# Gate and up projections of a feed-forward block by one level of Strassen's scheme, on one NeuronCore

## The chip, the cores and the metric

One core of one Trainium2 chip. The metric is the device time of one execution in microseconds; the kernel before takes 1882.98 us, the median of three runs.

## The reference, cut to what matters

One step of a hybrid decoder layer for 1024 prompt tokens and 8 sample tokens, 1032 in all, at width 1024: norm, input projection, retention and attention branches, output projection and residual, and then, where the change is,

```python
hn = _rms_norm(x, norm_ffn[l])
gate, up = jnp.split(hn @ w_gate_up[l], 2, axis=-1)
x = x + (jax.nn.silu(gate) * up) @ w_down[l]
```

with `D_FF = 2816`, so `w_gate_up` is 1024 x 5632 and `w_down` 2816 x 1024. A last norm gives the output. All is float32.

## The kernel before

Everything is transposed: a row block is 128 features on the partitions by 1032 tokens. A weight matrix comes in tiles of 128 output columns; the work on one tile is a *unit*. Each float32 operand is split into a high part, rounded to the matmul's format (F32R), and a low part, the remainder; a product is high x high + high x low + low x high.

`unit` (L621) is TensorE's work for a tile: for each of `kt` = 8 (down: 8, 7, 7) row blocks, three part pairs, three pieces of 344 tokens, so 72 (or 63) matmuls into one of two accumulators, `unit_ps[j % 2]`, three banks each. Two more banks, `task_banks`, serve small tasks.

```python
for part, (w, x) in enumerate(((0, hi), (0, lo), (1, hi))):
    for n in range(PIECES):
        mm = pe.matmul(unit_ps[s][:, n, 0:PIECE], w_part[:, slot, w, k0 + k, :],
                       x[:, k, n * PIECE:(n + 1) * PIECE],
```

The order of the work is written out by hand, one instruction list per engine, tied by semaphores. SP (`load`, L432) loads tile n + 1's 512 KB of weights into `w_raw` when tile n - 1 has been split. POOL (`split`, L570) makes the high (L578) and low (L580) parts in `w_part`, two slots. DVE takes a finished unit out of PSUM (`scaled`, L1362, times 1/rms) and so frees it; ACT does activations.

The stages around the change: the output projection, 8 units (U_OUT), whose result DVE adds to x (L1781; x comes back from memory into `temp`, two buffers, two tiles ahead), scales by the norm's gain (L1783) and splits (L1785) into `a_hi` and `a_lo`, while ACT squares (L1324) and DVE adds the squares up (L1790). The norm's sum over partitions is four small matmuls (`norm_sum`, L655, run at L662) inside the first gate unit; ACT takes roots (`norm_root`, L986), DVE the reciprocal (`norm_factor`, L1372). The feed-forward stage goes over the hidden features in chunks of 8, 7 and 7 blocks (L950): a gate unit and an up unit per block, DVE scales both (L1366), ACT does silu (L1330), DVE multiplies (L1806) and splits (L1809, L1811) into `b_hi`, `b_lo`; then 8 down units over the chunk, added to `wide` (L1817). So 44 gate and up units and 24 down units. In the retention stage, two F32R matmuls of 256 columns at a time are at L741.

## Time and profile before

| | |
|---|---|
| runs | 1882.72, 1882.98, 1883.71 us |
| profiled execution, span | 1883.9 us |
| TensorE busy | 1827.1 us, 97% |
| POOL, DVE, ACT busy | 39%, 36%, 16% |
| mean granted TensorE clock | 0.993 |

The profile is of one execution; its span is the time from the first instruction to the last, and the profiled execution has no time of its own beside it. It stands 0.9 us above the median of the runs. An engine's busy time leaves out register, branch, semaphore and DMA-issuing instructions. PE is TensorE's matmul side.

### The profile page before, as it was taken

How to read it: one execution, taken by the hardware profiler on the slowest of the kernel's cores; microseconds unless marked ns; L12 is line 12 of the kernel's file. 1: busy time of each engine (PE TensorE's matmuls, PEld its weight loads, DVE VectorE, ACT ScalarE, POOL GpSimd, SP SyncE). 2: the span in 40 equal slices, each digit the busy share in tenths (PEclk: the TensorE clock that was granted, in tenths of full speed). 3: DMA queues.
4: the chain of work that ended last, by engine and by line, in shares of the span. 5: the costliest groups of instructions: out<-in, count | busy, mean ns of one | idle time of the engine just before them, and what ended most of it. 6: DMA issues, size and time to landing. Idle time of an engine off the chain costs nothing.

```text
span 1883.9 us, 27979 instructions
## 1 busy us (share of the span) xinstructions
PE 1827.1 (97%) x11690; PEld 1784.5 (95%) x11690; DVE 682.1 (36%) x708; ACT 305.5 (16%) x598; POOL 738.4 (39%) x298
## 2 busy tenths in 40 slices
PE   7999999999999999999978999999999999999997
PEld 6989898989999999999977999999999999999997
DVE  4244444341222223134368663333113331133313
ACT  5011111100311055364002011000000000000002
POOL 3424333324333333333437444444444444444440
PEclk9999999999999999999989999999999999999999
DMA  6212121224222253437434211111111111111112
GB/s 250 67 52 67 47 67 47 79 71 157 91 70 95 84 179 88 153 117 203 124 104 135 89 58 54 45 45 45 45 45 45 52 43 50 45 45 45 42 47 101
DMA packets 187119, 154.85 MB, mean 82 GB/s; under 512 B 7065, under 2 KB 170897, under 8 KB 187065
## 3 DMA queue, kind: packets, MB, share of 16 engines
q1 hardware_dynamic: 155072, 100.87, 17.6%
q10 hardware_dynamic: 31993, 53.20, 8.4%
q8 instruction: 41, 0.67, 0.1%
q14 instruction: 13, 0.11, 0.0%
HBM read 116.14 MB, written 37.91 MB: 82 GB/s over the span
## 4 chain that ended last, share of the span: by engine, by line
PE 87%; DVE 6%; issue 2%; POOL 1%; ACT 1%; DMA 1%; ACTq 0%; DVEq 0%; POOLq 0%; SPq 0%
PE unit_ps L636 78%; PE task_banks L820 2%; PE task_banks L797 1%; DMA parts<-att_rows 1%; PE task_banks L807 1%; PE task_banks L724 1%; DVE o_tok L1497 1%; POOL b_lo L603 1%; PE task_banks L747 1%; PE task_banks L731 1%; PE task_banks L733 1%; DVE stats L1482 1%; DVE s_vparts L1431 1%; DVE s_otok L1497 1%; PE task_banks L782 0%
## 5 line engine op out<-in xcount | busy, mean ns | idle before, releaser
L636 PE MATMUL unit_ps<-a_hi,w_part 128*128 128x344 f32 x5280 | 1037.4, 325 | 6.8 <-DVE a_lo L1390 3.7
L636 PEld LDWEIGHTS unit_ps<-a_hi,w_part 128*128 128x128 f32 x5280 | 859.6, 189 | 17.2 <-issue 11.6
L578 POOL TENSOR_TENSOR w_part<-w_raw,consts 128x1024 fp32r<-128x1024 f32 (+1 forms) x142 | 337.3, 2375 | 1065.5 <-PE unit_ps L636 1051.4
L636 PE MATMUL unit_ps<-a_lo,w_part 128*128 128x344 f32 x2640 | 560.5, 321 | 0.0
L636 PEld LDWEIGHTS unit_ps<-a_lo,w_part 128*128 128x128 f32 x2640 | 446.7, 189 | 0.0
L580 POOL TENSOR_TENSOR w_part<-w_raw,w_part 128x1024 fp32r<-128x1024 f32 (+1 forms) x142 | 371.0, 2612 | 11.2
L636 PE MATMUL unit_ps<-b_hi,w_part 128*128 128x344 f32 x1440 | 267.5, 320 | 3.5 <-DVE b_lo L1766 3.4
L636 PEld LDWEIGHTS unit_ps<-b_hi,w_part 128*128 128x128 f32 x1440 | 233.9, 188 | 4.4 <-DVE b_lo L1766 3.9
L1366 DVE TENSOR_TENSOR temp<-unit_ps,rstd 128x1032 f32<-128x1032 f32 x44 | 54.2, 1232 | 306.7 <-PE unit_ps L636 306.5
L636 PE MATMUL unit_ps<-b_lo,w_part 128*128 128x344 f32 x720 | 152.4, 320 | 0.0
L1366 DVE TENSOR_TENSOR stage<-unit_ps,rstd 128x1032 f32<-128x1032 f32 x42 | 51.8, 1232 | 225.7 <-PE unit_ps L636 225.7
L1330 ACT ACTIVATE temp<-temp 128x1032 f32<-128x1032 f32 x22 | 23.5, 1070 | 617.0 <-DVE temp L1366 617.0
L636 PEld LDWEIGHTS unit_ps<-b_lo,w_part 128*128 128x128 f32 x720 | 121.4, 189 | 0.0
L1817 DVE TENSOR_TENSOR wide<-unit_ps,wide 128x1032 f32 x24 | 29.6, 1233 | 202.2 <-PE unit_ps L636 202.2
L1809 DVE CAST b_hi<-temp 128x1032 f32 x22 | 58.5, 2657 | 3.1
L1573 DVE COPY probs_t<-task_banks 128x512 f32<-128x512 f32 (+1 forms) x36 | 24.4, 677 | 86.1 <-PE task_banks L807 86.1
L1165 ACT ACTIVATE probs<-probs,o_ext 128x128 f32<-128x128 f32 (+1 forms) x96 | 42.2, 441 | 62.9 <-DVE o_ext L1570 62.8
L1806 DVE TENSOR_TENSOR temp<-temp 128x1032 f32<-128x1032 f32 x22 | 47.2, 2147 | 2.7
L1070 ACT ACTIVATE stage<-stage 128x1032 f32<-128x1032 f32 x24 | 25.6, 1068 | 114.6 <-DVE stage L1366 114.5
L1568 DVE TENSOR_TENSOR probs<-task_banks,bias 128x512 f32<-128x512 f32 (+1 forms) x36 | 24.2, 671 | 38.5 <-PE task_banks L797 38.5
L820 PEld LDWEIGHTS task_banks<-att_v,probs_t 128*128 128x128 f32 x280 | 33.5, 191 | 0.0
L820 PE MATMUL task_banks<-att_v,probs_t 128*128 (+1 forms) x280 | 33.2, 271 | 0.0
(188 smaller groups left out, 1083.9 us busy)
## 6 DMA issues: line engine op xcount, KB each, us to landing
w_raw<-in_w_in SPq DMA_DIRECT2D x58, 512.0 KB, 3.7
w_raw<-in_w_gate_up SPq DMA_DIRECT2D x44, 512.0 KB, 3.7
att_spill<-stage ACTq DMA_DIRECT2D x18, 516.0 KB, 2.7
att_in<-att_spill ACTq DMA_DIRECT2D x3, 3072.0 KB, 11.3
gate_spill<-stage ACTq DMA_DIRECT2D x16, 516.0 KB, 3.6
w_raw<-in_w_down SPq DMA_DIRECT2D x16, 448.0 KB, 3.7
x_spill<-wide SPq DMA_DIRECT2D x1, 4128.0 KB, 15.1
gate_r<-gate_spill SPq DMA_DIRECT2D x8, 516.0 KB, 5.1
```

Of the source, the lines that this page charges most:

```text
L578: pool.tensor_tensor(part[:, 0], raw, one, ALU.mult).then_inc(w_high, 1)
L580: pool.tensor_tensor(part[:, 1], raw, part[:, 0].bitcast(F32), ALU.subtract).then_inc(w_split, 1)
L636: mm = pe.matmul(unit_ps[s][:, n, 0:PIECE], w_part[:, slot, w, k0 + k, :], x[:, k, n * PIECE:(n + 1) * PIECE], start=(k == 0 and part == 0 ...
L820: mm = pe.matmul(ps[:, at:at + HD], probs_t[:, buf, e, blk, :], v, start=(x == 0), stop=(x == len(blocks) - 1))
L1070: act.activation(stage[:, j % 2, :], stage[:, j % 2, :], func).then_inc(silu_done, 1)
L1165: ins = act.activation(s, s, ACT.Exp, bias=o[:, HD + 1:HD + 2], accum_out=o[:, HD:HD + 1])
L1366: ins = dve.tensor_tensor(pieces(dst), ps, pieces(rstd[:]), ALU.mult)
L1497: ins = dve.tensor_scalar(o, o, moments[0:r, n, 0:1], spread[0:r, n:n + 1], ALU.subtract, ALU.mult)
L1573: empty(dve.tensor_copy(probs_t[:, buf, e].rearrange("p x t -> p (x t)")[:, 0:n * keys], ps), 2 + e)
L1806: step(dve.tensor_tensor(temp[:, 2, :], temp[:, 0, :], temp[:, 1, :], ALU.mult))
L1809: step(dve.tensor_copy(hi, temp[:, 2, :]))
L1817: dve.tensor_tensor(x, ps, x, ALU.add).then_inc(unit_free[j], 1)
```

## The change

Gate and up are now made two tiles (256 columns) at a time, a *half-pair* for gate (x = 0) and one for up (x = 1), 11 of each. The 1024 x 256 weights are a 2 x 2 matrix of blocks (4 row blocks x 128 columns), the activations too (4 row blocks x 516 tokens); seven products of half-size operands, with sums of blocks, take the place of eight. A product is 4 row blocks x 3 part pairs x 2 pieces of 258 tokens. The sums of activation blocks are made once, in `wide`, which takes the residual's place, so the residual x2 is stored and loaded back, and x has one buffer in `temp`. The differences of weight blocks are made for each half-pair on POOL (`mix`); high parts move from POOL to ACT (`part`), low parts stay on POOL (`low`). The four accumulators of two banks are shared: products 0, 2 and 4 accumulate in one, with copies (`snapshot`, ACT) in between; 1 and 5 use another; 3 and 6 a third; DVE adds accumulator and copy (`combine`). The hidden features h go to memory, and the down projection follows all gate and up work: rows of h are loaded back and split by ACT and DVE. The weight buffers raw_a (gate) and raw_b (up) hold one half-pair each, the slots of split parts one part per product. From the diff:

```diff
+U_DOWN = U_OUT + 8
 FF_CHUNKS = (8, 7, 7)
+U_FINAL = U_DOWN + 8 * len(FF_CHUNKS)
+
+HALF, QUAD, KH = TOKENS // 2, TOKENS // 4, KT // 2
+PAIRS_FF = D_FF // (2 * P)
+PRODUCTS, SNAPS, COMBOS = 7, 4, 4
...
+        pair_ps = [ctx.enter_context(nc.psum_tensor(f"pair_ps{g}", [P, 2, 512], F32)) for g in range(4)]
+        z_ps, q_ps, r_ps = (pair_ps[0], pair_ps[2]), pair_ps[1], pair_ps[3]
...
+        def source(s, raw):
+
+            return (raw[:, 0:KH, 0:P], raw[:, KH:KT, 0:P], mixed[:, 1], mixed[:, 0], mixed[:, 2], mixed[:, 3],
+                    raw[:, KH:KT, P:2 * P])[s]
+
+        MIXED_BEFORE = (0, 0, 2, 1, 3, 4, 0)
...
+            def pair_load(x, raw, t):
+
+                sp.dma_start(raw[:], w_gu[:, :, ds(t * 2 * P + x * D_FF, 2 * P)]).then_inc(pair_loaded[x], 16)
...
+            x_load(0)
+            for m in range(KT):
+                if m + 2 < KT:
+                    load(Place(U_OUT), m + 2, KT, w_out[:, :, (m + 2) * P:(m + 3) * P])
+                elif m + 2 == KT:
+
+                    sp.wait_ge(w_split, U_DOWN)
+                    pair_load(0, raw_a, 0)
+
+                sp.wait_ge(unit_free[m % 2], Place(U_OUT).half(m) + 1)
+                sp.dma_start(x2_spill[m], temp[:, 0, :]).then_inc(x2_stored, 16)
+                if m + 1 < KT:
+                    sp.wait_ge(x2_stored, 16 * (m + 1))
+                    sp.wait_ge(squared, CHUNKS + 2 + m)
+                    sp.wait_ge(a_raw, m + 1)
+                    x_load(m + 1)
+
+            sp.wait_ge(unit_done, U_DOWN)
+            pair_load(1, raw_b, 0)
+
+            def h_store(t):
+
+                sp.wait_ge(h_done, t * 2 + 2)
+                sp.dma_start(h_spill[ds(t * 2, 2)].rearrange("f p t -> p f t"), h_out[:]).then_inc(h_stored, 16)
+
+            with sp.Fori(0, PAIRS_FF - 1) as t:
+
+                sp.wait_ge(part_split, t * (2 * PRODUCTS) + PRODUCTS)
+                pair_load(0, raw_a, t + 1)
+                h_store(t)
+                sp.wait_ge(part_split, t * (2 * PRODUCTS) + 2 * PRODUCTS)
+                pair_load(1, raw_b, t + 1)
+
+            def down_load(c, m):
+
...
+            last = PRODUCTS * (2 * PAIRS_FF - 1)
+            sp.wait_ge(part_split, last)
+            for m in range(2):
+                down_load(0, m)
+
+            sp.wait_ge(h_stored, 16 * (PAIRS_FF - 1))
+            sp.wait_ge(product_done, last + 5)
+            for k in range(KH):
+                row_load(0, k)
+            sp.wait_ge(product_done, last + 6)
+            for k in range(KH, KT):
+                row_load(0, k)
+            h_store(PAIRS_FF - 1)
+            for m in range(2, 4):
+                down_load(0, m)
+
+            sp.wait_ge(product_done, last + PRODUCTS)
+            sp.wait_ge(x2_stored, 16 * KT)
+            for k in range(2):
+                sp.dma_start(wide[:, KH * k:KH * (k + 1), :], x2_spill[KH * k:KH * (k + 1)].rearrange("k p t -> p k t"))\
+                  .then_inc(x2_back[k], 16)
+
+            sp.wait_ge(combined, COMBOS * 2 * PAIRS_FF)
...
+            def low(t, x, s, raw):
+
+                pool.wait_ge(part_high, t * (2 * PRODUCTS) + (PRODUCTS * x + s + 1))
+                pool.tensor_tensor(part_slot(s)[:, 1], source(s, raw), part_slot(s)[:, 0].bitcast(F32), ALU.subtract).then_inc(part_split, 1)
...
+                b11, b12 = raw[:, 0:KH, 0:P], raw[:, 0:KH, P:2 * P]
+                b21, b22 = raw[:, KH:KT, 0:P], raw[:, KH:KT, P:2 * P]
+                pool.wait_ge(pair_loaded[x], t * 16 + 16)
+                if begun is not None:
+                    low(t, x, 0, raw)
+                    low(t, x, 1, raw)
+                    pool.wait_ge(unit_done, begun)
+                mix(t, x, 0, b12, b11)
+                mixed_by(t, x, 0)
+                mix(t, x, 1, b22, mixed[:, 0])
+                if begun is None:
+                    low(t, x, 0, raw)
+                    low(t, x, 1, raw)
+                low(t, x, 2, raw)
+                mix(t, x, 2, b22, b12)
+                low(t, x, 3, raw)
+                mixed_by(t, x, 1)
+                mix(t, x, 3, b21, mixed[:, 1])
+                low(t, x, 4, raw)
+                low(t, x, 5, raw)
+                low(t, x, 6, raw)
+
+            pair_weights(0, 0, raw_a, U_DOWN)
+            pair_weights(0, 1, raw_b)
+            with pool.Fori(0, PAIRS_FF - 1) as t:
+                pair_weights(t + 1, 0, raw_a)
+                pair_weights(t + 1, 1, raw_b)
+            for j in range(2):
+
+                pool.wait_ge(product_done, PRODUCTS * (2 * PAIRS_FF - 1) + 2 * j + 2)
+                split(Place(U_DOWN), j, FF_CHUNKS[0])
...
+            def product(t, x, s, ready=None):
+
+                ps = (z_ps[x], q_ps, z_ps[x], r_ps, z_ps[x], q_ps, r_ps)[s]
+                more = s in (2, 4, 6)
+                pe.wait_ge(part_split, t * (2 * PRODUCTS) + (PRODUCTS * x + s + 1))
+                for k in range(KH):
+                    if ready:
+                        pe.wait_ge(ready[0], ready[1] + k * ready[2])
+                    hi, lo = moving(s, k)
+                    for part, (w, a) in enumerate(((0, hi), (0, lo), (1, hi))):
+                        for n in range(2):
+                            mm = pe.matmul(ps[:, n, 0:QUAD], part_slot(s)[:, w, k, :], a[:, n * QUAD:(n + 1) * QUAD],
+                                           start=(k == 0 and part == 0 and not more), stop=(k == KH - 1 and part == 2),
+                                           skip_group_check=more)
+                mm.then_inc(product_done, 1)
...
+                product(t, x, 0, ready=(a_ready, 2 * KT + 1, 1) if first_pair else None)
+                if first_pair:
+                    pe.wait_ge(unit_free[1], U_DOWN // 2)
+                else:
+                    combos_by(t, x, -1)
+                product(t, x, 1, ready=(a_ready, 2 * KT + KH + 1, 1) if first_pair else None)
+                snaps_by(t, x, 1)
+                product(t, x, 2, ready=(s_ready, 1, 3) if first_pair else None)
+                if not first_pair:
+                    combos_by(t, x, 0)
+                product(t, x, 3, ready=(s_ready, 2, 3) if first_pair else None)
+                snaps_by(t, x, 2)
+                product(t, x, 4, ready=(s_ready, 3, 3) if first_pair else None)
+                if first_pair:
+                    for j in range(2):
+                        norm_sum(j)
+                combos_by(t, x, 1)
+                product(t, x, 5)
+                if first_pair:
+                    for j in range(2, 4):
+                        norm_sum(j)
+                    pe.wait_ge(s_ready, 3 * KH + 1)
+                snaps_by(t, x, 3)
+                product(t, x, 6)
+
+            pair(0, 0, True)
+            pair(0, 1, True)
+            with pe.Fori(0, PAIRS_FF - 1) as t:
+                for x in range(2):
+                    pair(t + 1, x)
+
...
+            def twin(kt, hi, lo):
+
+                for j in range(2):
+                    pe.wait_ge(w_split, U_DOWN + j + 1)
+                pe.wait_ge(combined, COMBOS * (2 * PAIRS_FF - 1) + 3)
+                for k in range(kt):
+                    pe.wait_ge(h_ready, k + 1)
...
+            def part(t, x, s, free=True):
+
+                raw = (raw_a, raw_b)[x]
+                act.wait_ge(pair_loaded[x], t * 16 + 16)
+                if free:
+                    act.wait_ge(product_done, t * (2 * PRODUCTS) + (PRODUCTS * (x - 1) + s + 1))
+                if MIXED_BEFORE[s]:
+                    act.wait_ge(mixed_ready, t * 8 + (4 * x + MIXED_BEFORE[s]))
+                act.activation(part_slot(s)[:, 0], source(s, raw), ACT.Copy).then_inc(part_high, 1)
...
+            def snapshot(t, x, i):
+
+                s = (0, 2, 3, 4)[i]
+                act.wait_ge(product_done, t * (2 * PRODUCTS) + (PRODUCTS * x + s + 1))
+                ps = r_ps if i == 2 else z_ps[x]
+                act.activation(halves(snap[:, i, :]), ps[:, :, 0:QUAD], ACT.Copy).then_inc(snap_done, 1)
...
+            act.wait_ge(unit_done, U_DOWN - 1)
+            part(0, 0, 0, False)
+            part(0, 0, 1, False)
+            row_high(KT - 1)
+            snapshot(0, 0, 0)
+            part(0, 0, 2, False)
+            sums_high(KH - 1)
+            part(0, 0, 3, False)
+            square(KT - 1)
+            part(0, 0, 4, False)
+            act.activation(s4_hi[:], wide[:, KH:KT, first], ACT.Copy).then_inc(s_high, 1)
+            snapshot(0, 0, 1)
+            part(0, 0, 5, False)
+            part(0, 0, 6, False)
+            for s in range(3):
+                part(0, 1, s)
+            snapshot(0, 0, 2)
+            part(0, 1, 3)
+            snapshot(0, 0, 3)
+            part(0, 1, 4)
             norm_root(Place(T_NORM2))
+            part(0, 1, 5)
+            part(0, 1, 6)
+
+            def silu(t):
+
+                for j in range(2):
+                    act.wait_ge(gate_ready, t * 2 + (j + 1))
+                    act.activation(temp[:, j, :], temp[:, j, :], ACT.Silu).then_inc(gate_silu, 1)
+
+            def pair_steps(t, x, following):
+
+                snapshot(t, x, 0)
+                if following:
+                    part(*following, 0)
+                    part(*following, 1)
+                if x == 1:
+                    silu(t)
+                snapshot(t, x, 1)
+                if following:
+                    part(*following, 2)
+                snapshot(t, x, 2)
+                if following:
+                    part(*following, 3)
+                snapshot(t, x, 3)
+                if following:
+                    for s in range(4, PRODUCTS):
+                        part(*following, s)
+
+            with act.Fori(0, PAIRS_FF - 1) as t:
+                pair_steps(t, 1, (t + 1, 0))
+                pair_steps(t + 1, 0, (t + 1, 1))
+            pair_steps(PAIRS_FF - 1, 1, None)
...
+            for m in range(KT):
+                k = m - KH
+                ps = take(Place(U_OUT), m)
+                dve.wait_ge(x_back, 16 * (m + 1))
+                x2 = temp[:, 0, :]
+                dve.tensor_tensor(pieces(x2), ps, pieces(x2), ALU.add).then_inc(unit_free[m % 2], 1)
+                dve.wait_ge(unit_free[m % 2], Place(U_OUT).half(m) + 1)
+                dve.tensor_scalar(wide[:, m, :], x2, gains[:, 1, m:m + 1], None, ALU.mult).then_inc(a_raw, 1)
...
+                a11, a12 = wide[:, k, first], wide[:, m, first]
+                a21, a22 = wide[:, k, second], wide[:, m, second]
+                dve.wait_ge(a_ready, 2 * KT + m + 1)
+                step(dve.tensor_tensor(a22, a21, a22, ALU.add))
+                step.settle()
+                step(dve.tensor_tensor(a21, a11, a21, ALU.subtract))
+                step.settle()
+                step(dve.tensor_tensor(a11, a22, a11, ALU.subtract))
+                step.settle()
+                dve.tensor_tensor(a12, a12, a11, ALU.subtract).then_inc(s_raw, 1)
+                if m < KT - 1:
+                    add_square(m)
+                dve.wait_ge(s_raw, k + 1)
+                dve.wait_ge(s_high, 3 * k + 1)
+                part_low(s_lo[:, k, first], a11, s2_hi[:, k, :], s_ready)
+                dve.wait_ge(s_high, 3 * k + 2)
+                part_low(s_lo[:, m, second], a22, a_hi[:, k, second], s_ready)
+                dve.wait_ge(s_high, 3 * k + 3)
+                part_low(s_lo[:, k, second], a21, a_lo[:, k, second], s_ready)
+            add_square(KT - 1)
+            dve.wait_ge(s_high, 3 * KH + 1)
+            part_low(s_lo[:, KH:KT, first], wide[:, KH:KT, first], s4_hi[:], s_ready)
+            dve.wait_ge(x2_stored, 16 * KT)
+            dve.wait_ge(summed, KT + 1)
...
+            def combine(t, x, n, out):
+
+                s, i = ((1, 0), (4, 2), (5, 3), (6, 1))[n]
+                ps = (q_ps, z_ps[x], q_ps, r_ps)[n]
+                b, h = ((0, first), (1, second), (0, second), (1, first))[n]
+                dve.wait_ge(product_done, t * (2 * PRODUCTS) + (PRODUCTS * x + s + 1))
+                dve.wait_ge(snap_done, t * (2 * SNAPS) + (SNAPS * x + (SNAPS if n == 1 else i + 1)))
+                dve.tensor_tensor(halves(out[:, b, h]), ps[:, :, 0:QUAD], halves(snap[:, i, :]), ALU.add).then_inc(combined, 1)
+
+            def gate_pair(t, start=False):
+
+                if not start:
+                    dve.wait_ge(h_done, t * 2)
+                for n in range(COMBOS):
+                    combine(t, 0, n, temp)
+                if start:
+                    norm_factor(T_END)
+                    dve.wait_ge(rstd_ready, 1)
+                dve.wait_ge(combined, t * (2 * COMBOS) + COMBOS)
...
+                    dve.tensor_tensor(temp[:, j, :], temp[:, j, :], rstd[:], ALU.mult).then_inc(gate_ready, 1)
+
...
+                for n in range(COMBOS):
+                    combine(t, 1, n, h_out)
+                dve.wait_ge(combined, t * (2 * COMBOS) + 2 * COMBOS)
+                for j in range(2):
+                    step(dve.tensor_tensor(h_out[:, j, :], h_out[:, j, :], rstd[:], ALU.mult))
+                step.settle()
+                for j in range(2):
+                    dve.wait_ge(gate_silu, t * 2 + (j + 1))
+                    dve.tensor_tensor(h_out[:, j, :], h_out[:, j, :], temp[:, j, :], ALU.mult).then_inc(h_done, 1)
+
+            gate_pair(0, True)
+            up_pair(0)
+            with dve.Fori(0, PAIRS_FF - 1) as t:
+                step.enter(t, 2)
+                gate_pair(t + 1)
+                dve.wait_ge(h_stored, t * 16 + 16)
+                up_pair(t + 1)
+                step.leave(PAIRS_FF - 1)
```

## Rows read from the trace of the kernel before

**Rows 1.** The profile page: its head and the busy time of each engine

```profile
span 1883.9 us, 27979 instructions
...
PE 1827.1 (97%) x11690; PEld 1784.5 (95%) x11690; DVE 682.1 (36%) x708; ACT 305.5 (16%) x598; POOL 738.4 (39%) x298
```

**Rows 2.** The page: the chain that ended last, by engine and by line

```profile
PE 87%; DVE 6%; issue 2%; POOL 1%; ACT 1%; DMA 1%; ACTq 0%; DVEq 0%; POOLq 0%; SPq 0%
PE unit_ps L636 78%; PE task_banks L820 2%; PE task_banks L797 1%; DMA parts<-att_rows 1%; PE task_banks L807 1%; PE task_banks L724 1%; DVE o_tok L1497 1%; POOL b_lo L603 1%; PE task_banks L747 1%; PE task_banks L731 1%; PE task_banks L733 1%; DVE stats L1482 1%; DVE s_vparts L1431 1%; DVE s_otok L1497 1%; PE task_banks L782 0%
```

**Rows 3.** Windows: length, busy us (xcount) of each engine, granted clock, DMA share, GB/s

```profile
1126.20:1216.80 90.60, 90.60 (x576) 90.60 (x575) 38.62 (x22) 10.39 (x9) 41.66 (x16) 1.00 0.16 46
1300.00:1400.00 100.00, 100.00 (x636) 100.00 (x635) 12.79 (x11) 1.07 (x1) 41.92 (x18) 1.00 0.16 48
```

**Rows 4.** Timeline of PE at 121 us: start us, us from there to end

```profile
121.73 0.41 PE L741 MATMUL task_banks<-s_vparts,s_kparts 72*128 72x256 f32 x2
121.97 0.63 PE L636 MATMUL unit_ps<-a_hi,w_part 128*128 128x344 f32 x3
```

**Rows 5.** Groups of POOL by shape: busy us, mean ns of one | idle before

```profile
L580 POOL TENSOR_TENSOR w_part<-w_raw,w_part 128x1024 fp32r<-128x1024 f32 x126 | 335.4, 2662 | 9.9
L578 POOL TENSOR_TENSOR w_part<-w_raw,consts 128x1024 fp32r<-128x1024 f32 x126 | 303.3, 2407 | 974.7 <-PE unit_ps L636 960.6 <-DMA w_raw<-in_w_in 14.1
...
L578 POOL TENSOR_TENSOR w_part<-w_raw,consts 128x896 fp32r<-128x896 f32 x16 | 34.0, 2123 | 90.8 <-PE unit_ps L636 90.8
```

**Rows 6.** Groups of ACT by shape, whole run

```profile
L1318 ACT ACTIVATE b_hi<-wide 128x1032 fp32r<-128x1032 f32 x8 | 8.5, 1067 | 57.4 <-DVE wide L1757 57.4
...
L1127 ACT ACTIVATE att_v<-task_banks 128x512 f32<-128x512 f32 x12 | 7.0, 599 | 9.4 <-PE task_banks L782 9.4
```

**Rows 7.** Groups of DVE by shape, whole run

```profile
L1806 DVE TENSOR_TENSOR temp<-temp 128x1032 f32<-128x1032 f32 x22 | 47.2, 2147 | 2.7
...
L1811 DVE TENSOR_TENSOR b_lo<-temp,b_hi 128x1032 f32 x22 | 27.1, 1234 | 2.7
...
L1568 DVE TENSOR_TENSOR probs<-task_banks,bias 128x512 f32<-128x512 f32 x34 | 23.3, 686 | 37.3 <-PE task_banks L797 37.3
...
L1783 DVE TENSOR_SCALAR a_hi<-wide,gains x8 | 11.6, 1454 | 1.3 <-DVE wide L1781 1.3
...
L1376 DVE RECIPROCAL rstd<-rstd 128x1032 f32<-128x1032 f32 x1 | 6.6, 6602 | 6.9 <-ACT rstd L991 6.9
```

**Rows 8.** DMA issues, whole run: KB each, median us from issue to landing

```profile
w_raw<-in_w_gate_up SPq DMA_DIRECT2D x44, 512.0 KB, 3.7
...
x_spill<-wide SPq DMA_DIRECT2D x1, 4128.0 KB, 15.1
...
s_state<-in_state_ret ACTq DMA_DIRECT2D x4, 1024.0 KB, 5.7
out_s_ret<-s_state ACTq DMA_DIRECT2D x4, 1024.0 KB, 4.5
```

**Rows 9.** DMA issues from 1050 to 1110 us, x and weight loads in pairs

```profile
temp<-x_spill SPq DMA_DIRECT2D x4, 516.0 KB, 3.3
w_raw<-in_w_out SPq DMA_DIRECT2D x3, 512.0 KB, 4.9
```

**Rows 10.** Windows around idle stretches of PE, columns as in rows 3

```profile
995.00:1010.00 15.00, 9.75 (x58) 8.73 (x57) 13.73 (x9) 4.26 (x4) 11.25 (x4) 1.00 0.39 121
...
330.00:333.00 3.00, 3.00 (x14) 2.94 (x13) 1.01 (x2) 0.00 (x0) 0.00 (x0) 0.50 0.59 175
...
965.00:970.00 5.00, 0.21 (x1) 0.21 (x2) 4.97 (x3) 0.00 (x0) 4.86 (x2) 0.50 0.01 4
970.00:975.00 5.00, 5.00 (x20) 4.94 (x20) 2.88 (x4) 0.00 (x0) 1.97 (x1) 0.50 0.33 97
975.00:980.00 5.00, 5.00 (x35) 4.97 (x35) 3.53 (x6) 0.00 (x0) 0.00 (x0) 0.99 0.04 11
```

**Rows 11.** Groups of PE from 1110 to 1120 us: the sum of the norm

```profile
L662 PE MATMUL task_banks<-temp,consts 128*128 128x258 f32 x6 | 1.9, 398 | 1.9 <-DVE temp L1790 1.9
```

271 lines of the change are left out of this document (170 added, 101 removed).

## The prediction

> **What bounds the kernel now.** I read the page's head first: TensorE (PE) is busy 97% of a 1883.9 us span, no other engine over 39% [rows 1]. That alone could be an engine waiting while its records overlap, so the chain of waits comes next: 87% of it is PE, and one line, the matmul of `unit`, has 78% [rows 2]. The windows of the feed-forward stage settle it: 636 matmuls in 100 us, at full clock, with no idle time, while in the gate and up windows DVE is busy 43%, ACT 11% and POOL 46%, and in the down window less [rows 3]. One 128x344 matmul is worth 100/636 = 157.2 ns. Prices of matmuls come from such spacing, not from the length of a record, since they overlap. Four units, which are gate and up of 128 columns twice, take 90.6/2 = 45.3 us [rows 3]. So work taken from PE counts in full, as long as PE is still fed. The others have slack, but they feed PE through semaphores, and the new order decides whether that slack is in the right place.
>
> **The matmuls.** Gate and up: 44 units of 8x3x3 = 72, 3168 matmuls of 344 columns, 498.0 us. After: 22 half-pairs (11 gate, 11 up) of 7 products of 4x3x2 = 24, 3696 matmuls of 258 columns. No row shows a stream of these; the nearest is the split-float pair of 256 columns in the retention stage: two of them take 0.24 us, from the first's start to the start of the matmul behind them, 120 ns each, with a weight load before each as here [rows 4]. From 256 to 344 columns the price rises 37 ns, so 258 cost 120.8. 3696 x 120.8 = 446.5 us: **-51.5 us**. A product lasts 2.90 us, a half-pair 20.3, one turn of the new loop (gate and up of 256 columns) 40.6 against 45.3 before. Bounds: 120 ns (-54.5) and 157.2, which is a rival. The Trainium skill has a rule against this change: "TensorE: Matmul & The Clock Gate", back-to-back issue gap, gives streams with weight loads 81 ns at 128 columns and 131 at 512; between them, as an estimate, 258 columns would cost 0.90 of 344, and the stage would grow by 25 us. The trace has 0.77, and the sum goes by the trace. The down projection keeps its 1584 matmuls: 0.
>
> **POOL and ACT, per half-pair.** POOL: 7 low parts and 4 differences of 512 elements. 1024 cost 2.41 and 896 2.12 us, so 512 cost 1.27: 14 us, or 17.7 if all are slowed as the mean low part of now is (2.66) [rows 5]. Under 20.3, so not a bound by amount. ACT: 7 high parts and 4 snapshots at 0.60 [rows 6], 6.6 us. DVE: 4 combinations at 0.69, then for a gate two full-width multiplications, for an up four; one costs 1.23 us alone, 2.15 beside POOL [rows 7]. All hidden by amount. Order is another matter.
>
> **The wait that the loop adds.** SP's turn t is: load the next gate weights (raw_a), wait for h of this pair (`h_store`), store it, then load the next up weights (raw_b). So raw_b is asked for only when DVE has finished the up pair, after its last product; its buffer has been free since some 2 us into that up pair. Take 0 as the end of the up pair's last product, which is where PE begins the next gate pair.
> - DVE: latency 0.2, last combination 0.7, two multiplications (one beside POOL's last low part) 2.15 + 1.23, two more 1.23 each. h is done at 6.8.
> - SP issues the store at 6.9, raw_b at 7.4. The same shape alone (1024 KB in rows of 1 KB, the state load) lands in 5.7; a 1024 KB store takes 4.5 [rows 8]. A 512 KB load issued right behind a 516 KB one lands in 4.9, not 3.7 [rows 8, 9], so 1.2 us for each half megabyte in front: 7.4 + 5.7 + 2.3 = 15.4. Bounds: 12.5 if the store doesn't delay it and nothing slows DVE (h done at 6.2); 18.1 if POOL slows all four of DVE's.
> - ACT's list is fixed: snapshot 0, high parts 0 and 1 **of the next half-pair**, snapshot 1. Its parts wait for raw_b, so snapshot 1 stands behind a DMA that it doesn't need: 15.4 + 2 x 0.6 + 0.6 + 0.1 = 17.3.
> - PE may not accumulate product 4 into that bank before snapshot 1. It would begin product 4 at 4 x 2.90 = 11.6: **5.7 us idle in every turn**. Bounds 2.8 and 8.4.
> - Behind it nothing more is late: POOL splits the up parts from 15.4 to about 30 and needs only product-by-product lead; the up pair begins near 28 and wants its first part then. In the up pair ACT's parts need raw_a, issued right behind raw_b (lands near 19), so that half is covered.
> - The clock. From 965 to 970 us PE is idle and the granted clock is 0.50, that is 1.2 GHz; it stays there until 975: 20 matmuls in 5 us, then 35 in the next 5, so 15 missing at 157 ns, 2.4 us. Another return, from 330 to 333, has 14 at 0.50 where 19 fit, 0.8 us [rows 10]. I take 1.8 us per stall, between them and nearer to the longer idle. The Trainium skill, "TensorE: Matmul & The Clock Gate", HAM oscillation, warns of a loop that waits for a DMA in each turn and pays the clock's fall each time; the two stretches agree, and without the falls the loop would cost 18 us less.
> - 10 turns x (5.7 + 1.8) = **+75 us**, bounds 28 and 108 (with 2.4 of clock). Break-even for the loop alone is 4.7 per turn.
>
> **The start.** Before, the stage began with 1.9 us of waiting for the norm's sum [rows 11]. Now the last output unit is followed by: add 1.23, gain 1.45, ACT high 1.07, DVE low 1.23, four half-width sums, three ACT highs, then low parts [rows 6, 7]. With DVE some 2 us behind (its work per unit is now about 10 us of 11.3 alone, more beside POOL), product 0 waits 2.0, product 1 0.2, product 2 3.2, product 3 1.8 (a part that POOL splits late), product 4 0.1: it begins at 18.9, not 11.6, **7.3**. Product 5 waits for a combination behind the 2064-element low part: **1**, the norm's small matmuls 0.8. The third norm sum waits for ACT's root, which stands behind five high parts of the next half-pair, and those behind six POOL operations (22.2 + 6 x 1.27 = 29.9); a high part (0.6) and the root with what it loads (two instructions, up to 1.9 by rows 6) end at 32.4, PE idle since 25.7, **6.7**, and a slow clock 1.8. Then the reciprocal, 6.6 us [rows 7], and two multiplications hold silu, and with it snapshot 1 of the first up pair: **2**. Sum 19.6 less the old 1.9: **+17.7**, bounds 8 and 26. The single buffer for x (a store of at most 4.5 and a load of 3.3 [rows 8, 9], partly beside 4.7 of work) fits in a unit's 11.3: 0; cover gone, it would cost its excess over 11.3.
>
> **The end of the loop.** The down stage reads h back from memory. Most rows land before PE stops, but DVE splits them only after its up tail: 6.8 + 1.23 + 0.1 = 8.1 us idle, 1.8 of clock: **+9.9**, bounds 7 and 16. Then PE needs a row per 18 x 157 = 2.8 us and DVE makes one in 1.23 to 2.15: covered. Residual reload, rows of later chunks and the weights queued between them are some 11 MB on SP's queue, at the 3.7 us per MB of the 4128 KB spill (15.1) [rows 8] 40 us, under the 22 + 68 us that the first chunk's matmuls last: 0.
>
> **Sum.** -51.5 + 17.7 + 75 + 9.9 = +51.1. The profiled execution's span is 1883.9, 0.9 above the median of the runs (1883.0); span 1935, so **1934 us**.
>
> **Rivals.**
> - **The load comes sooner, no clock loss.** raw_b isn't held by the store, 2.8 us idle per turn, clock whole in most: -51.5 + 17.7 + 28 + 9.9 = +4, 1887 us. For it: from 995 to 1010 us PE was idle for 5.3 of 15 us, in several gaps, and the clock stayed at 1.00 [rows 10]; against it: the same queue, where the later of two lands 1.2 us later than alone [rows 9].
> - **Not slower.** If raw_b lands by 9.6 in the gate pair, product 4 finds its snapshot and the loop costs nothing: -51.5 + 17.7 + 9.9 = -24, 1859 us. It decides at that point, 9.6; for it, that buffer and queue are free long before and my reading of who waits could have one link too many; against it, DVE's tail takes 6.2 us at least and the load alone 5.7.
> - **Weight loads set the pace.** A 258-column matmul still takes 157.2 ns: 581.0 us, +83.0 instead of -51.5. Four products then last 15.1, so a turn's idle is 2.2 and the clock holds: 22 instead of 75. 1934 + 134.5 - 53 = 2015 us. Against it: rows 4. The Trainium skill's rule on the issue gap, above, points this way.
> - **The change doesn't cut the work:** excluded by the loops, 22 x 7 x 24.
>
> **Chances.** Forecast (5 to 8 us idle per turn): 0.70, its own range 1908 to 1972. Sooner load: 0.13. Not slower: 0.12. Weight loads: 0.05. 0.2% (3.8 us) is about what can be told from no change. Faster: 0.12 and a quarter of the second case, 0.15; same 0.04; slower 0.81. The range from 1882 to 1972 leaves out the third and fourth cases and a little of the others.
>
> **What would show it.** Right: ten PE gaps of 5 to 6 us, each 11.6 us into a gate pair, ended by ACT's snapshot, itself after a high part released by the raw_b DMA; PE clock dips in each; 258-column starts 121 ns apart; a gap of 6 to 7 us in the first pair ended by the root; one near 8 us at the down stage. Wrong: an unbroken PE in the loop, or spacing near 157 ns.

## The result, and the profile after

The changed kernel takes 1936.4 us (median of four runs, 1935.3 to 1938.0), the kernel before 1883.4 beside it: ratio 1.0284, 95% interval 1.0270 to 1.0298. It is 53 us slower; 1934 was predicted, with a range of 1882 to 1972.

The page of the changed kernel: its head, the busy time of each engine, the chain that ended last.

```profile
span 1934.5 us, 29775 instructions
...
PE 1803.9 (93%) x12218; PEld 1757.4 (91%) x12218; DVE 716.3 (37%) x803; ACT 496.6 (26%) x895; POOL 849.5 (44%) x452
...
PE 72%; DVE 10%; DMA 6%; issue 6%; ACT 2%; POOL 2%; ACTq 0%; SPq 0%; DVEq 0%; POOLq 0%
PE unit_ps L819 46%; PE pair_ps L1144 17%; DMA raw_b<-in_w_gate_up 4%; PE task_banks L1002 1%; PE task_banks L979 1%; DMA parts<-att_rows 1%; DVE h_out L2199 1%; PE task_banks L989 1%; PE task_banks L906 1%; DVE h_out L2203 1%; POOL b_lo L741 1%; PE task_banks L929 1%; PE task_banks L913 1%; PE task_banks L915 1%; DMA kv_b<-sample_rows 1%
```

TensorE (PE) has 23 us less busy time than before, although there are 528 more matmuls, and a span 51 us longer. It is busy for 93% of it instead of 97 [rows 1], and its share of the chain fell from 87 to 72%; DVE has 10 and DMA 6, of which 4 are a load, the one of `raw_b` [rows 2].

Windows of the changed kernel, columns as in rows 3: from the end of the last output-projection unit to the last Strassen matmul, from there to the end of the last down unit, and one turn of the loop.

```profile
1104.30:1647.10 542.80, 473.55 (x3705) 469.68 (x3704) 190.53 (x166) 197.88 (x299) 339.49 (x246) 0.92 0.21 66
1647.10:1912.70 265.60, 254.01 (x1585) 253.51 (x1584) 71.83 (x50) 21.41 (x21) 107.83 (x44) 0.97 0.29 97
1234.70:1282.50 47.80, 42.20 (x336) 42.00 (x336) 15.98 (x14) 16.74 (x26) 29.20 (x23) 0.93 0.21 66
```

These two stretches are 808.4 us. In the kernel before, the same work, from 1108.3 to 1862.0, is 753.7: **+54.7**. The spans differ by 50.6 only because the profiled execution of the changed kernel reached the first mark 4.0 us earlier, in code that the change doesn't touch; behind the last down unit the two have 21.9 and 21.8 us.

In the loop the granted clock is 0.93. The ten idle stretches that were forecast are there. The waits of the changed kernel, 1150 to 1640 us: engine line <- what it waited for: us, times, longest.

```profile
DVE temp L2178 <- ACT snap L1608: 149.3, 10, 16.0
POOL mixed L749 <- DMA raw_b<-in_w_gate_up: 132.6, 10, 13.4
ACT slots_a L1601 <- DMA raw_b<-in_w_gate_up: 119.1, 10, 12.2
...
PE pair_ps L1144 <- ACT snap L1608: 56.5, 10, 5.9
```

PE is idle ten times, 56.5 us in all, 5.65 on average, each time ended by ACT's `snap`. ACT's high part of the next half-pair and POOL's first difference wait for the DMA of `raw_b` just as often. DVE's longest wait also hangs on the snapshot. The timeline of one turn shows the links (start us, us, engine, line; in brackets idle time and what ended it):

```profile
1215.90 0.69 DVE L2178 TENSOR_TENSOR h_out<-pair_ps,snap 128x516 f32<-128x516 f32 x1 [2.29 <-PE pair_ps L1144]
...
1216.58 1.31 POOL L758 TENSOR_TENSOR slots_b<-raw_a,slots_b 128x512 fp32r<-128x512 f32 x1 [1.59 <-ACT slots_b L1601]
1216.63 3.49 DVE L2199 TENSOR_TENSOR h_out<-h_out,rstd 128x1032 f32<-128x1032 f32 x2
...
1220.25 2.38 DVE L2203 TENSOR_TENSOR h_out<-h_out,temp 128x1032 f32<-128x1032 f32 x2
...
1222.79 0.40 SPq L627 DMA_DIRECT2D h_spill<-h_out  x1
...
1223.44 0.38 SPq L600 DMA_DIRECT2D raw_b<-in_w_gate_up  x1
...
1231.16 1.15 ACT L1601 ACTIVATE slots_a<-raw_b 128x512 fp32r<-128x512 f32 x2 [11.86 <-DMA raw_b<-in_w_gate_up]
...
1232.22 0.58 ACT L1608 ACTIVATE snap<-pair_ps 128x516 f32<-128x516 f32 x1
...
1232.93 0.79 PE L1144 MATMUL pair_ps<-a_lo,slots_b 128*128 128x258 f32 x2 [5.61 <-ACT snap L1608]
```

The up pair's last product ends just ahead of 1215.9, where DVE's last combination starts. From there: h done at 1222.6, store asked for at 1222.8, `raw_b` at 1223.4, landed at 1231.1, two high parts, the snapshot, PE at 1232.9. DVE is also slower beside POOL's operation: the two multiplications that start with it take 3.49 us, the next two, alone, 2.38. The queue's part, from the page of the changed kernel (KB each, us from issue to landing):

```profile
h_spill<-h_out SPq DMA_DIRECT2D x11, 1032.0 KB, 5.3
...
raw_b<-in_w_gate_up SPq DMA_DIRECT2D x11, 1024.0 KB, 7.7
```

Three more idle stretches, from the timeline of PE: the root of the third norm, the end of the loop, and one that was not forecast, ahead of the third down tile.

```profile
1139.36 2.09 PE L844 MATMUL pair_ps<-rstd,consts 128*128 128x258 f32 x4 [5.66 <-ACT rstd L1245]
...
1654.15 1.20 PE L1207 MATMUL unit_ps<-a_hi,w_part 128*128 128x344 f32 x3 [7.02 <-DVE a_lo L2122]
...
1683.07 1.20 PE L819 MATMUL unit_ps<-a_hi,w_part 128*128 128x344 f32 x3 [4.56 <-POOL w_part L718]
```

### The profile page after: what moved, and what is told of

Read it like the earlier page. It is cut to its first block, busy times and chain, and to the rows that moved or that the text cites. A ratio compares the mean times of both kernels' runs of the same rounds, so it can differ in the third digit from the quotient of the medians.

```text
span 1934.5 us, 29775 instructions
## 1 busy us (share of the span) xinstructions
PE 1803.9 (93%) x12218; PEld 1757.4 (91%) x12218; DVE 716.3 (37%) x803; ACT 496.6 (26%) x895; POOL 849.5 (44%) x452
## 3 DMA queue, kind: packets, MB, share of 16 engines
q1 hardware_dynamic: 140560, 132.58, 21.7%
## 4 chain that ended last, share of the span: by engine, by line
PE 72%; DVE 10%; DMA 6%; issue 6%; ACT 2%; POOL 2%; ACTq 0%; SPq 0%; DVEq 0%; POOLq 0%
PE unit_ps L819 46%; PE pair_ps L1144 17%; DMA raw_b<-in_w_gate_up 4%; PE task_banks L1002 1%; PE task_banks L979 1%; DMA parts<-att_rows 1%; DVE h_out L2199 1%; PE task_banks L989 1%; PE task_banks L906 1%; DVE h_out L2203 1%; POOL b_lo L741 1%; PE task_banks L929 1%; PE task_banks L913 1%; PE task_banks L915 1%; DMA kv_b<-sample_rows 1%
## 5 line engine op out<-in xcount | busy, mean ns | idle before, releaser
L819 PE MATMUL unit_ps<-a_hi,w_part 128*128 128x344 f32 x3792 | 763.5, 327 | 10.3 <-POOL w_part L718 4.6
L819 PEld LDWEIGHTS unit_ps<-a_hi,w_part 128*128 128x128 f32 x3792 | 620.1, 190 | 20.5 <-issue 16.5
L819 PE MATMUL unit_ps<-a_lo,w_part 128*128 128x344 f32 x1896 | 404.2, 322 | 0.0
L819 PEld LDWEIGHTS unit_ps<-a_lo,w_part 128*128 128x128 f32 x1896 | 322.1, 190 | 0.0
L718 POOL TENSOR_TENSOR w_part<-w_raw,w_part 128x1024 fp32r<-128x1024 f32 (+1 forms) x98 | 257.1, 2623 | 7.7
L1144 PE MATMUL pair_ps<-a_hi,slots_a 128*128 128x258 f32 x1056 | 179.3, 285 | 4.4 <-issue 3.0
L1144 PE MATMUL pair_ps<-a_lo,slots_b 128*128 128x258 f32 x528 | 109.6, 315 | 57.6 <-ACT snap L1608 56.5
L1144 PEld LDWEIGHTS pair_ps<-a_hi,slots_a 128*128 128x128 f32 x1056 | 150.7, 192 | 4.9 <-issue 3.3
L819 PE MATMUL unit_ps<-b_hi,w_part 128*128 128x344 f32 x720 | 134.2, 320 | 3.6 <-DVE b_lo L2114 3.4
L819 PEld LDWEIGHTS unit_ps<-b_hi,w_part 128*128 128x128 f32 x720 | 116.9, 188 | 4.7 <-DVE b_lo L2114 4.0
```

The costliest lines, as they stand in the source:

```text
L718: pool.tensor_tensor(part[:, 1], raw, part[:, 0].bitcast(F32), ALU.subtract).then_inc(w_split, 1)
L1144: mm = pe.matmul(ps[:, n, 0:QUAD], part_slot(s)[:, w, k, :], a[:, n * QUAD:(n + 1) * QUAD], start=(k == 0 and part == 0 and not more), sto ...
```

## The experiments

They ran later, in two sets. The kernel before stands beside each: 1892.3 us (7 runs, 1885.8 to 1893.4) beside the load, snapshot, store and root runs, 1890.2 (9 runs, 1883.2 to 1894.2) beside the others. That is longer than in the first comparison, and with a wider spread; the record doesn't say whether the chip was the same. The ratios below are to these runs. The profiled executions there reach the end of the last output-projection unit up to 11.8 us later than the first profile of the changed kernel, most with clock falls near 145, 240 or 335 us. So each edit's worth is read from the stretches behind that mark, against 542.8 and 265.6. The snapshot, store, first-tile and rows edits have one run each; only their stretches are compared.

### The changed kernel again

No edit.

> The changed kernel itself once more, beside the other kernels of this set, because the kernel before took 1892 us here against 1883 earlier while its gate/up and down stages have no part in that: in the profiled executions of this set the last query unit ended 5.5 to 11.8 us later than in the first profile of the changed kernel, with more falls of the granted clock between 140 and 340 us. Theory (the extra time lies ahead of both versions' gate and up work): about 1892 + 53 = 1945 us, with the stretch from the last query unit to the last pair matmul at 542.8 us and the down stage at 265.6 us as before. Rival (the spread belongs to the new stages): the stretch from the last query unit on differs by more than 2 us from 808.4 us.

Measured: 1945.5 us (1942.5 to 1945.8, 4 runs), ratio 1.0286 (1.0269 to 1.0304). Windows over the two stretches, columns as in rows 3:

```profile
1113.60:1655.90 542.30, 472.26 (x3705) 468.42 (x3704) 190.48 (x165) 197.70 (x299) 339.42 (x246) 0.92 0.21 66
1655.90:1921.40 265.50, 253.94 (x1584) 253.45 (x1584) 71.81 (x50) 21.47 (x21) 107.79 (x44) 0.97 0.29 97
```

807.8 us against 808.4. The rival falls: what differs from the first comparison lies ahead of the change's stages. ("Query unit" in the text on record is the last output-projection unit.)

### The load ahead of the store

```diff
-                h_store(t)
                 sp.wait_ge(part_split, t * (2 * PRODUCTS) + 2 * PRODUCTS)
                 pair_load(1, raw_b, t + 1)
+                h_store(t)
...
+                if i == 1 and not (isinstance(t, int) and t == 0 and x == 0):
+                    act.wait_ge(combined, t * (2 * COMBOS) + COMBOS * x)
```

The second part is needed with the first: snapshot 1 overwrites a copy that DVE's last combination of the half-pair before still reads. In the changed kernel only the lateness of `raw_b`, which is asked for behind a wait for h, keeps the two apart. That is read from the code; no run leaves the wait out.

> In each turn SP asks for raw_b before it waits for h and stores it; snapshot 1 gets a wait of its own for DVE's last combination, which the late load had stood in for. Theory (the idle time of each turn is the late raw_b in front of snapshot 1): all ten stalls of 5.6 us go and the clock stays at 1.00, a turn takes 14 x 2.89 = 40.5 us instead of 47.8, the kernel 1936 - 73 = 1863 us. Rival 1 (POOL, at 85% of a half-pair in this order, is next in line): PE then waits for low parts and a turn ends between 41 and 45 us, 1870 to 1905. Rival 2 (not the load but the slow start of product 4 through the bank or DVE): stalls stay, 1936.

Measured: 1868.8 us (1864.2 to 1872.0, 4 runs), ratio to the kernel before 0.9877 (0.9845 to 0.9909), so 77 us less than the changed kernel in the run above. Windows, columns as in rows 3 (the two stretches, and 40.4 us inside the loop), then the DMA issues in the loop, KB each and us to landing:

```profile
1115.30:1582.40 467.10, 454.44 (x3704) 452.62 (x3704) 220.15 (x165) 197.62 (x298) 377.20 (x246) 0.99 0.24 77
1582.40:1848.40 266.00, 254.27 (x1585) 253.73 (x1584) 71.75 (x51) 21.57 (x21) 107.78 (x44) 0.97 0.29 97
1240.00:1280.40 40.40, 40.40 (x338) 40.40 (x337) 18.97 (x15) 17.16 (x27) 33.48 (x23) 1.00 0.24 78
```

```profile
h_spill<-h_out SPq DMA_DIRECT2D x10, 1032.0 KB, 4.9
raw_b<-in_w_gate_up SPq DMA_DIRECT2D x10, 1024.0 KB, 5.0
```

The price of a matmul is best read from two instructions that return with each turn. First this run's `raw_b` load, 336 matmuls apart, then in the kernel before the multiplication of h (L1806), 144 matmuls of 344 columns apart:

```profile
1200.07 0.37 SPq L600 DMA_DIRECT2D raw_b<-in_w_gate_up  x1
...
1240.55 0.37 SPq L600 DMA_DIRECT2D raw_b<-in_w_gate_up  x1
```

```profile
1250.01 2.17 DVE L1806 TENSOR_TENSOR temp<-temp 128x1032 f32<-128x1032 f32 x1
...
1272.74 2.17 DVE L1806 TENSOR_TENSOR temp<-temp 128x1032 f32<-128x1032 f32 x1
```

Gate and up take 467.1 us instead of 542.8: **-75.7**, all of it in the loop, where PE now has no idle stretch over 0.3 us and a full clock. The down stage is as before, 266.0. A turn is 40.48 us, 120.5 ns for each matmul; in the kernel before it is 22.73/144 = 157.8 ns. (A window also counts the matmuls that lie across its edges: 338 have a part in 40.40 us, but 335 start there; 636 have a part in the 100 us of rows 3, but 634 start there. So a window's count gives a price 0.4 to 0.8% too low.) `raw_b` is asked for at 1200.1, in the up pair's first product and 28 us ahead of the store (1228.2), and lands in 5.0 us. Swapping two lines on SP, with the wait that this needs, takes away the whole of the loop's loss. Both rivals fall: the stalls are gone, and POOL, busy 33.5 of 40.4 us, keeps up.

### The snapshot ahead of the parts that wait for the load

```diff
                 snapshot(t, x, 0)
-                if following:
-                    part(*following, 0)
-                    part(*following, 1)
                 if x == 1:
+                    if following:
+                        part(*following, 0)
+                        part(*following, 1)
                     silu(t)
                 snapshot(t, x, 1)
+                if x == 0:
+                    part(*following, 0)
+                    part(*following, 1)
                 if following:
                     part(*following, 2)
```

and the same wait for DVE as above.

> The load stays late; in the gate half-pair ACT takes snapshot 1 ahead of high parts 0 and 1 of the next half-pair. Theory (the load costs only through what stands behind it in ACT's list): the stall in front of product 4 goes. Snapshot 2 now stands behind parts 0 to 2, which end near 15.4 + 2.6 + 0.6, so it is taken at 19.2, and product 6, due at 17.4, waits 1.8 to 2.5 us, too short for the clock to fall: a turn 42.5 to 43.5 us, the kernel about 1885 us. Rival (PE needs the weights themselves so early): little changes, 1930 or more.

Measured: 1906.5 us (one run); gate and up, from 1109.8 to 1615.9, take 506.1: -36.7. Waits in the loop, then windows over the two idle stretches of a turn, columns as in rows 3:

```profile
POOL mixed L749 <- DMA raw_b<-in_w_gate_up: 132.8, 10, 13.5
...
PE pair_ps L1144 <- POOL slots_a L758: 20.8, 10, 2.3
...
PE pair_ps L1144 <- ACT snap L1610: 13.2, 9, 1.5
```

```profile
1278.00:1283.00 5.00, 2.98 (x25) 2.77 (x24) 1.29 (x2) 2.13 (x4) 4.99 (x5) 1.00 0.15 46
1289.00:1292.00 3.00, 1.54 (x13) 1.34 (x12) 0.69 (x1) 2.97 (x5) 3.00 (x3) 1.00 0.00 0
```

The link through ACT is real: `raw_b` is as late as before (POOL waits ten times for 13 us), but half of the loop's loss is gone. The 36.7 us are 22.5 of idle time (56.5 us before, 20.8 + 13.2 now) and about 15 of slow clock, since no turn has a fall, less a little for the second restart. The turn is 44.5 us and the total 1906.5, where at most 43.5 and about 1885 were expected. What is left is the same link, one snapshot on: product 6 of the gate pair needs snapshot 2, and that stands behind parts 0 to 2, which wait for `raw_b` and POOL's differences (the row names a low part on POOL, which ends beside the snapshot), 2.1 us a turn; this wait was expected. The second was not: product 2 of the up pair waits 1.5 us for a snapshot that stands behind further parts and behind an instruction that loads an activation table, which takes 1.28 us in this trace. 3.5 us idle in two pieces, 9 us apart, leave the clock at 1.00.

### The store behind the load, with the wait left

```diff
-                h_store(t)
-                sp.wait_ge(part_split, t * (2 * PRODUCTS) + 2 * PRODUCTS)
+                sp.wait_ge(h_done, t * 2 + 2)
                 pair_load(1, raw_b, t + 1)
+                sp.dma_start(h_spill[ds(t * 2, 2)].rearrange("f p t -> p f t"), h_out[:]).then_inc(h_stored, 16)
```

> SP still waits for h, but then loads raw_b first and stores h behind it. Theory: of the stall, the store's bytes in the queue are 2.0 to 2.3 us, the wait for DVE the rest; raw_b lands 5.7 after its issue instead of 7.7, PE is idle 3.2 us in each turn instead of 5.6, with a fallen clock in most turns: 1936 - 24 = 1912 us, or about 1898 where the clock holds. Rival (the queue runs the two side by side, the order does not matter): 1936.

Measured: 1934.2 us (one run), gate and up 528.1: -14.7. DMA issues in the loop (KB, us to landing), and PE's wait:

```profile
h_spill<-h_out SPq DMA_DIRECT2D x10, 1032.0 KB, 8.7
raw_b<-in_w_gate_up SPq DMA_DIRECT2D x10, 1024.0 KB, 6.6
```

```profile
PE pair_ps L1144 <- ACT snap L1608: 38.7, 10, 4.1
```

The load lands 6.6 us after its issue instead of 7.7, and is issued 0.65 sooner: 1.75 us, which is what PE's idle stretch loses (5.65 to 3.87). Alone the load took 5.0, so a store beside it costs 1.6 us even when issued behind it. So of a turn's 5.65 us the order of the two makes up 1.75, the store beside the load 1.6 more, and some 2.3 are left for the wait for h; the last number is an estimate by difference, no run has the wait without a store. Only 1.3 to 1.5 of the 1.75 us come off the turn, 14.7 in all where 24 were expected. The clock takes back the rest. Windows of one turn from the moment PE resumes, first of the changed kernel, then of this one:

```profile
1232.90:1235.90 3.00, 2.97 (x14) 2.98 (x15) 0.00 (x0) 1.64 (x3) 3.00 (x3) 0.50 0.16 51
1235.90:1238.90 3.00, 3.00 (x21) 3.00 (x21) 0.14 (x1) 0.68 (x2) 3.00 (x4) 0.73 0.00 0
1238.90:1241.90 3.00, 3.00 (x28) 3.00 (x27) 1.25 (x2) 1.13 (x2) 3.00 (x3) 1.00 0.00 0
```

```profile
1239.80:1242.80 3.00, 3.00 (x14) 3.00 (x15) 0.00 (x0) 1.64 (x3) 3.00 (x3) 0.50 0.92 310
1242.80:1245.80 3.00, 3.00 (x16) 3.00 (x16) 0.00 (x0) 0.46 (x1) 3.00 (x4) 0.50 0.00 1
1245.80:1248.80 3.00, 3.00 (x27) 3.00 (x27) 0.99 (x2) 0.88 (x3) 3.00 (x3) 1.00 0.00 0
```

Of the changed kernel's 3 us windows the first has 14 matmuls and the second 21, where 25 fit; here they are 14 and 16. The clock had fallen 2.3 us before PE resumed in the one and 0.8 us before in the other, so more of the slow stretch falls on work. In it a 258-column matmul starts every 215 ns instead of 120.5. Counted by their starts, this turn has 20 slow matmuls in the changed kernel (1.9 us lost) and 26 here (2.5 us). Other turns differ: 13 to 24 in the changed kernel, 160 in all ten, which is 15.1 us; 12 to 26 here, 194 in all, 18.3 us. So the idle time fell by 17.8 us, the clock took back 3.2, and the stretch shows 14.7.

### The root ahead of the parts

```diff
-            for s in range(3):
-                part(0, 1, s)
             snapshot(0, 0, 2)
-            part(0, 1, 3)
             snapshot(0, 0, 3)
-            part(0, 1, 4)
             norm_root(Place(T_NORM2))
-            part(0, 1, 5)
-            part(0, 1, 6)
+            for s in range(PRODUCTS):
+                part(0, 1, s)
```

> ACT takes the norm's roots, and the two snapshots before them, ahead of all high parts of the first up half-pair. Theory (the third norm matmul waits for a root that stands behind parts and POOL's differences): the gap of 5.7 us in the first half-pair goes and so does its fall of the clock, 1936 - 7 = 1929 us. Rival (the reciprocal and silu behind it hold the first up half-pair instead, or its weights come too late): under 3 us gained, 1933 to 1936.

Measured: 1935.1 us (1927.6 to 1938.5, 4 runs), ratio 1.0223 (1.0189 to 1.0257) where the changed kernel has 1.0286. The window over gate and up, and PE's row after the stall that is left:

```profile
1112.50:1648.30 535.80, 468.94 (x3705) 465.52 (x3704) 192.02 (x166) 197.92 (x299) 341.22 (x246) 0.93 0.21 67
```

```profile
1154.64 0.51 PE L1144 MATMUL pair_ps<-s_hi,slots_a 128*128 128x258 f32 x2 [3.21 <-ACT snap L1608]
```

-7.0 us (7.1 with the down stage), as expected. The 5.66 us idle stretch is gone and with it a fall of the clock; 3.21 us come back ahead of product 2 of the first up pair, ended by a snapshot that now stands behind the parts and, here too, behind an activation-table load of 1.28 us.

### The first down tile ends before the second

```diff
-                for k in range(kt):
+                order = [(k, j) for k in range(KH) for j in range(2)]
+                order += [(k, j) for j in range(2) for k in range(KH, kt)]
+                for k, j in order:
                     pe.wait_ge(h_ready, k + 1)
-                    for j in range(2):
+                    if True:
```

> Only the first two down tiles are changed: interleaved over the row groups of the shorter part alone, then the first tile finishes before the second. Theory (the third down tile waited 4.6 us because the interleaved pair holds both slots of split weights to its end, and then lost 1.5 to 2 us of clock): the first slot is free some 5 us sooner, the idle stretch before the third tile (4.56 us) goes below 0.5 us and so does the fall of the clock at it; down stage 265.6 us -> about 259.5 us, nothing changes ahead of it. Rival (POOL is the bound: its split of 2.4 + 3.2 us starts late for another reason, such as the raw weights landing late): idle of 3 us or more stays, down stage 263 us or more.

Measured: 1938.9 us (one run). The window of the down stage, and PE's row at the third tile:

```profile
1655.90:1915.10 259.20, 251.77 (x1584) 251.27 (x1584) 71.54 (x50) 21.68 (x21) 107.94 (x44) 0.99 0.30 99
```

```profile
1687.67 0.71 PE L819 MATMUL unit_ps<-a_hi,w_part 128*128 128x344 f32 x3 [0.41 <-POOL w_part L718]
```

265.6 to 259.2 us, **-6.4**: the idle stretch went from 4.56 to 0.41 us, and no clock fall follows. The rival falls: POOL's split (2.4 + 3.3 us) only waited for the slot.

### Two row groups split early

```diff
-            def up_pair(t):
+            def up_pair(t, early=0):
                 for n in range(COMBOS):
                     combine(t, 1, n, h_out)
+                for k in range(early):
+                    row_low(0, k)
```

with the last turn of DVE's loop written out, `early` 2 there.

> Only VectorE's order at the end of the pair loop is changed: the low parts of the first two row groups of h are split before the last half-pair's combinations finish with their multiplications. Theory (PE's 7.0 us idle at the loop's end is VectorE's tail of the last combinations, then the first row group's split): PE resumes once the last combinations have left PSUM, idle 7.0 -> 2 to 3 us, and the clock may not fall; from the last query unit to the end of the down stage 808.4 -> 802 to 804 us. Rival (the rows' high parts come too late from ACT, or the PSUM reads are what PE waits for): idle stays at 6 us or more, 807 us or more.

Measured: 1938.4 us (one run). The window of the down stage, and PE's first row in it:

```profile
1655.60:1914.70 259.10, 253.40 (x1585) 252.89 (x1584) 72.24 (x50) 21.61 (x21) 107.83 (x44) 0.99 0.30 100
```

```profile
1657.63 0.71 PE L1207 MATMUL unit_ps<-a_hi,w_part 128*128 128x344 f32 x3 [2.02 <-DVE a_lo L2122]
```

Idle 7.02 to 2.02 us, the stage 265.6 to 259.1: -6.5. The two stretches are 801.9 us, just under the 802 to 804 expected. So PE had waited for DVE's tail, not for h. A fall of the clock still follows it, and the third tile still waits, 3.7 us.

### The four edits together

Load ahead of store, root ahead of parts, first tile to its end, two rows early.

> Four edits together: the load of the second weight buffer goes ahead of the store of h, the root of the third norm comes ahead of the parts it waited behind, the first two down tiles no longer hold both slots to their end, and two row groups are split early. Theory (each stall is a queueing order of its own, so the gains add): from the last query unit to the end of the down stage 808.4 - 75.6 (measured for the load alone) - 7.1 (measured for the root alone) - 6 - 5 = 714.7 us, so 1868.8 - 18 = 1851 us against 1892 for the kernel before, ratio about 0.978. Rival (the edits compete: with the load early, POOL and VectorE share more of their time, and the root's gain was partly clock that falls anyway): the root, the twin and the rows together give less than 10 us, 1859 us or more.

Measured: 1849.9 us (1847.4 to 1857.4, 5 runs), ratio to the kernel before **0.9804** (0.9782 to 0.9826). The page's head, and the windows of the two stretches:

```profile
span 1845.4 us, 29782 instructions
...
PE 1781.2 (97%) x12218; PEld 1737.3 (94%) x12218; DVE 749.9 (41%) x803; ACT 496.2 (27%) x895; POOL 887.9 (48%) x452
```

```profile
1106.20:1570.30 464.10, 453.95 (x3704) 452.56 (x3704) 221.84 (x166) 197.50 (x298) 379.37 (x246) 0.99 0.24 78
1570.30:1823.90 253.60, 251.63 (x1584) 251.39 (x1584) 71.14 (x50) 21.77 (x21) 107.13 (x44) 0.99 0.30 102
```

717.7 us against 714.7 expected and 808.4 in the changed kernel. With the load early, the root gains 3.0 us instead of 7.0 (467.1 to 464.1). The idle time shrinks as before, 5.66 to 3.21 us, but here the clock does fall at the 3.21 us, at 1147, which it did not in the root run; the two edits of the down stage give 12.4 of 266.0, nearly the sum of what they gave alone. The rival's point, the gains compete, is right for the root alone, its number (under 10 us for the three) is not: 15.4. This version is faster than both kernels, 40 us below the one before.

## Why the prediction was right

The direction, the loop's mechanism and its size came out as predicted. That the total lies within 2 us is partly luck: single terms were off, and part of them cancelled. The terms, predicted and measured in the two stretches:

| | predicted | measured |
|---|---|---|
| matmuls | -51.5 | -54.5 |
| start | +17.7 | +19.8 |
| loop | +75 | +75.7 |
| end of the loop, down stage | +9.9 | +15.6 |
| kernel before, not priced | 0 | -1.9 |
| sum | +51.1 | +54.7 |

- **The matmuls.** A 258-column matmul costs 120.5 ns in the unbroken loop, where 120.8 was taken from two matmuls of another stage [rows 4]: 3696 cost 445.4 us. A 344-column one costs 157.8, not the 157.2 read from a window's count: the old 3168 cost 499.9. The rule of the Trainium skill ("TensorE: Matmul & The Clock Gate", back-to-back issue gap), from which 258 columns would, as an estimate, cost 0.90 of 344, doesn't hold for this stream: 120.5/157.8 is 0.76. The rival "weight loads set the pace" falls with it.
- **The loop**, 5.7 idle and 1.8 clock a turn predicted: 75.7 us by the run that removes it. The idle time is 5.65; the clock costs 1.2 to 2.3, 1.5 on average; the rest, some 0.4, is an estimate by difference. The chain was right link by link: h at 6.8 (seen 6.8), load asked for at 7.4 (7.6), landed at 15.4 (15.3), snapshot at 17.3 (17.0). Inside it, the load alone took 5.0, not 5.7, and the store cost it 2.7, not 2.3; the two errors partly cancel. The Trainium skill's warning (HAM oscillation, on the same page) agrees with the trace: the clock falls in every one of the ten turns.
- **Load sooner, no clock loss** (1887): this rival fails on both points. The store did hold the load, 7.7 us instead of 5.0, and the clock fell in all ten turns even at 3.9 us idle. Its own case, 2.8 us a turn, was not run. **Not slower** (1859): its own point was a landing by 9.6; it was 15.3. That point is reached by swapping two lines, and the result then is on that side, 0.988 of the kernel before.
- **The start**: with 467.1 us for gate and up and no loss in the loop, 467.1 - 445.4 = 21.7 are left, +19.8 less the old 1.9, inside the bounds. Idle time was over-priced: 12.6 us instead of 17.0, of it 5.66 for the root (6.7 predicted), 3.0 at product 0 (2.0), and 3.9 in four smaller ones. The 2 us by which the reciprocal would hold silu did not appear. What was too small is the clock: it falls three times there, the prediction counts one fall.
- **The end of the loop**: 7.0 us idle (8.1). The down stage is 265.6 us; 1584 matmuls at 157.8 ns are 250.0, so 15.6 are lost. The run with the first tile finished early takes 6.4 of it away, and about what the prediction has is left. **The missed step** is this third tile: the prediction puts the down stage's matmuls at 0 and doesn't follow the two slots of split weights through the interleaved first two tiles. Both slots come free at their end, and the split behind them takes 5.6 us.
- **The sum**: the measured terms make 56.6. The kernel before was 1.9 us dearer in these stretches than its 4752 matmuls at 157.8 and its 1.9 us of waiting (753.7 against 751.8), which leaves the 54.7 measured, 3.6 over the forecast. The medians differ by 53.0 only, since the profiled execution of the changed kernel had gained 4 us ahead of the change; in the repeated comparison they differ by 55.
- **Slips in the working** that didn't decide anything: the fallen clock from 970 to 980 us was priced at 157 ns a matmul where 35 fill 5 us, so 2.1 us rather than 2.4; the earliest h is 5.8 by its own rows, not 6.2, so the lower bound of the idle time is 2.4, not 2.8; POOL's 17.7 us a half-pair doesn't follow from rows 5, which give about 15.5; in the loop with the load first it is busy 16.8.

What stays open: why the stages ahead of the change take longer in some executions. The traces show where. In the retention stage PE comes to a product on `o_tok` three times; in some executions it waits there for 2.25 us for DVE's operation on `s_otok` (2.50 us long, beside POOL's split), in others 0.15. In the ten profiles all 16 falls of the clock in this stage are at such a wait of 2.25 us, and four of the 20 waits have no fall. The end of the output projection moves with them: 1104.3 us in the first profile of the changed kernel, with no such wait, 1108.3 in that of the kernel before, with two waits and one fall, 1116.1 with three of each. What makes DVE late is not shown.

## What to carry to other kernels

Fewer operations on the busiest engine came through in full (55 us), and were lost to one instruction order in a queue with time to spare: a load that needs nothing stood behind a store that waits for the last result. When a loop is rewritten, write down for each DMA when its buffer is free and when the queue gets to it, and for each list of an engine which instruction behind a DMA wait doesn't need it. A wait that comes too late may also stand in for one that is missing: look for what it kept apart before moving it.
